# First expert block: rows selected by TensorE instead of gathered from DRAM

## What was changed

The 64 rows of block 0 are selected by a product: `HOT0` holds a one where a token's rank for expert 0 is the row's number, and TensorE multiplies the normed rows by it, which gives the block already transposed. Half of the chunks are made ahead of the list, half behind it, in place of some idle products and of the transposes. Block 0 is not gathered any more; its copies out read the new banks, and its staging copies name slot 0 directly, with no look at the list. The store of the normed rows moves ahead of the load of expert 3, the load of expert 2 waits for the last of the new products, and the three projection loads move behind the expert layer.

```diff
+        TURN_ACT, TURN_DVE = (0, 4, 1, 5), (2, 6, 3, 7)
+        HOT0 = tmp[:, 0, 0:NB * ROWS].rearrange("p (b r) -> p b r", b=NB)
...
+            ts(sm[:, 0, 0:NB], CH[:, :, 0], -float(MAX_ITEMS * ROWS), float(MAX_ITEMS * ROWS), ALU.mult, ALU.add)
...
             tt(A[:, 0:64], rank, m1, ALU.mult)
+            tt(sm[:, 1, 0:NB], sm[:, 0, 0:NB], b3(rank)[:, :, 0], ALU.add)
             link(tt(B[:, 0:64], rank, m2, ALU.mult))
+            tt(HOT0, io128[:, 0:ROWS].unsqueeze(1).to_broadcast([P, NB, ROWS]),
+               sm[:, 1, 0:NB].unsqueeze(2).to_broadcast([P, NB, ROWS]), ALU.is_equal).then_inc(M("idx"), 1)
...
                 load(1)
+                sp.wait_ge(sem("xn"), NB * (2 * layer + 2))
+                sp.dma_start(xn_dram.rearrange("(b p) f -> p b f", p=P), XN).then_inc(sem("rows_out"), 16)
                 landed(0)
                 if layer == 0:
                     sp.wait_ge(*full("mod", 5))
                 load(3)
                 landed(1)
-                sp.wait_ge(sem("xn"), NB * (2 * layer + 2))
-                sp.dma_start(xn_dram.rearrange("(b p) f -> p b f", p=P), XN).then_inc(sem("rows_out"), 16)
                 sp.wait_ge(sem("rows_out"), 16 * layer + 16)
+                sp.wait_ge(M("tx_up"), 1)
                 load(2)
                 sp.wait_ge(sem("items"), layer + 1)
-                if layer == 0:
-
-                    sp.dma_start(W1L, io["rwkv_w1"][0].rearrange("(c p) f -> p c f", p=P)).then_inc(sem("lora_in"), 16)
-                    sp.dma_start(A1L, io["rwkv_a1"][0].rearrange("(c p) f -> p c f", p=P)).then_inc(sem("lora_in"), 16)
-                    sp.dma_start(G1L, io["rwkv_g1"][0].rearrange("(c p) f -> p c f", p=P)).then_inc(sem("lora_in"), 16)
...
             moe(0)
+            sp.dma_start(W1L, io["rwkv_w1"][0].rearrange("(c p) f -> p c f", p=P)).then_inc(sem("lora_in"), 16)
+            sp.dma_start(A1L, io["rwkv_a1"][0].rearrange("(c p) f -> p c f", p=P)).then_inc(sem("lora_in"), 16)
+            sp.dma_start(G1L, io["rwkv_g1"][0].rearrange("(c p) f -> p c f", p=P)).then_inc(sem("lora_in"), 16)
...
-                for k in range(4):
+                for k in range(1, 4):
                     gather(k % 2, k, peeled=True)
...
                 act.wait_ge(sem("rest_out"), 16)
-                stage_up(0, expert(0))
-                turned(0, 1)
+                stage_up(0)
+                turned(0)
+                act.wait_ge(sem("items"), layer + 1)
+                pairs_of = act.value_load(CN[0:1, 0:1], min_val=NEXP // 2, max_val=MAX_ITEMS // 2)
...
                 stage_up(1, expert(1))
-                stage_down(0, expert(0))
+                stage_down(0)
...
-                stage_up(0, expert(0))
-                turned(0, 1)
+                v.wait_ge(sem("rest_out"), 16)
+                stage_up(0)
+                turned(0, 1, 7)
...
                 out = open_bank(pe, "list", layer)
                 pe.wait_ge(*free("lbias", layer + 1))
-                keep_warm(bank("lbias", layer), 3)
+                pe.wait_ge(*free("logit", layer + 1))
+                keep_warm(bank("lbias", layer), 1)
+
+                def first_rows(out, chunks):
+                    for k, c in enumerate(chunks):
+                        for b in range(NB):
+                            last = mm(out[:, k * ROWS:(k + 1) * ROWS], XN[:, b, c * P:(c + 1) * P], HOT0[:, b, :],
+                                      start=(b == 0), stop=(b == NB - 1))
+                    return last
+
+                pe.wait_ge(M("idx"), 1)
+                pe.wait_ge(sem("xn"), NB * (2 * layer + 2))
+                first_rows(PS[:, 6, :], TURN_ACT)
                 pe.wait_ge(sem("hot"), layer + 1)
                 for k in range(8):
                     last = mm(out[:, 0:MAX_ITEMS], HOTR[:, k, :], HOTI[:, k, :], start=(k == 0), stop=(k == 7))
                 last.then_inc(filled["list"], 1)
+                first_rows(PS[:, 7, :], TURN_DVE).then_inc(M("tx_up"), 1)
...
-                keep_warm(PS[:, 5, :], 5)
-                turn(0, 16)
-                pair(lambda d: d, [32, 16], first=True)
+                pair(lambda d: d, [16, 16], first=True)
```

More of the change, by code:

```diff
@@ L886, in moe @@
                 halves = xn_dram.rearrange("s (h f) -> (s h) f", h=2)
-                gathered = gp.alloc_register(f"gathered{layer}")
+                gathered = [gp.alloc_register(f"gathered{layer}{n}") for n in range(2)]
                 indexed = [gp.alloc_register(f"indexed{layer}{n}") for n in range(2)]
@@ L891, in gather @@
                 def gather(n, k, peeled=False):
-                    if not peeled or k >= 2:
-                        gp.wait_ge(M(f"xg_in{n}"), 16 if peeled else gathered)
+                    if not peeled or k == 3:
+                        gp.wait_ge(M(f"xg_in{n}"), 16 if peeled else gathered[n])
                     gp.tensor_copy(IDX[:, n:n + 1], LI[:, k:k + 1] if peeled else LI[:, bass.ds(k, 1)]
@@ L902, in gather @@
                         gp.reg_add(taken[n], taken[n], 4)
-                    elif k >= 2:
+                    elif k == 3:
                         gp.wait_ge(M("tx_up"), 2 * k - 3)
@@ L925, in moe @@
                     gp.reg_mov(scaled[n], 2 * n + 6)
-                gp.reg_mov(gathered, 16)
+                for n in range(2):
+                    gp.reg_mov(gathered[n], 16 * n)
                 with gp.Fori(0, pairs_of - 2) as i:
-                    gp.reg_add(gathered, gathered, 16)
                     for n in range(2):
+                        gp.reg_add(gathered[n], gathered[n], 16)
                         gather(n, i * 2 + n + 4)
@@ L936, in moe @@
                     gp.wait_ge(M(f"row_out{n}"), pairs_of * 32)
-                gp.reg_add(gathered, gathered, 16)
+                for n in range(2):
+                    gp.reg_add(gathered[n], gathered[n], 16)
                 gp.wait_ge(sem("rows_out"), 16 * layer + 16)
                 for n in range(2):
-                    gp.wait_ge(M(f"xg_in{n}"), gathered)
+                    gp.wait_ge(M(f"xg_in{n}"), gathered[n])
                 for b in range(NB):
@@ L1136, in moe @@
                                          ).then_inc(sem("xn"), 1)
[L1137 to L1142, removed]
                 step = {d: act.alloc_register(f"act_step{layer}_{d}") for d in (0, 2, 3, 4, 5)}
@@ L1145, in moe, with stage_up @@
                 counted = lambda d: step[d]
[L1147 to L1153, removed]
+                def stage_up(n, e=None):
+                    act.wait_ge(sem("landed"), layer * NEXP + 1 if e is None else e)
+                    slot = expert_slots[:, 0, UP_DVE:UP] if e is None else \
+                        expert_slots[:, bass.ds((e + 3) % SLOTS, 1), UP_DVE:UP]
+                    nc.scalar.copy(up_stage[n][:, UP_DVE:UP], slot).then_inc(M("staged_a"), 1)
@@ L1155, in stage_down @@
+                def stage_down(n, e=None, downs=None):
                     if downs is not None:
                         act.wait_ge(M("down"), downs)
[L1157 to L1166, removed]
+                    slot = expert_slots[:, 0, UP + DOWN_DVE:EXPW] if e is None else \
+                        expert_slots[:, bass.ds((e + 3) % SLOTS, 1), UP + DOWN_DVE:EXPW]
+                    nc.scalar.copy(down_stage[n][:, DOWN_DVE:2048], slot).then_inc(M("staged_a"), 1)
@@ L1167, in turned @@
+                def turned(n, turns=None):
+                    if turns is None:
+                        act.wait_ge(*full("list", layer + 1))
+                    else:
+                        act.wait_ge(M("tx_up"), turns)
+                    for k, c in enumerate(TURN_ACT):
+                        ps = PS[:, 6, k * ROWS:(k + 1) * ROWS] if turns is None else PS[:, n, k * ROWS:(k + 1) * ROWS]
+                        last = nc.scalar.activation(XgT[:, n, c, :], ps, ACT.Identity,
                                                     bias=MOD[:, L, c:c + 1], scale=MOD[:, L, 8 + c:9 + c])
@@ L1189, in moe, with expert @@
                 act.wait_ge(sem("rest_out"), 16)
-                stage_up(0, expert(0))
-                turned(0, 1)
+                stage_up(0)
+                turned(0)
+                act.wait_ge(sem("items"), layer + 1)
+                pairs_of = act.value_load(CN[0:1, 0:1], min_val=NEXP // 2, max_val=MAX_ITEMS // 2)
+                def expert(k):
+                    return act.value_load(CN[0:1, bass.ds(k + 8, 1)], min_val=layer * NEXP + 1,
+                                        max_val=layer * NEXP + NEXP)
                 stage_up(1, expert(1))
-                stage_down(0, expert(0))
+                stage_down(0)
                 pair(lambda d: d, 0, first=True)
@@ L1603, in moe @@
                 route(v, link, layer, M, mod)
-                pairs_of = v.value_load(CN[0:1, 0:1], min_val=NEXP // 2, max_val=MAX_ITEMS // 2)
                 def expert(k):
@@ L1612, in moe, with stage_up, stage_down, turned @@
                 counted = lambda d: step[d]
```

(31 more changed lines are left out.)

## The program it belongs to

```python
def _moe(h, router_w, router_b, w1, w3, w2):
    B, S, D = h.shape                     # 1, 512, 1024
    t = h.reshape(-1, D)
    n_tok = t.shape[0]
    s = jax.nn.sigmoid(t.astype(jnp.float32) @ router_w.astype(jnp.float32))
    sel = (s + router_b.astype(jnp.float32)).reshape(n_tok, N_EXPERT_GROUPS, EXPERTS_PER_GROUP)
    group_score = jnp.sum(lax.top_k(sel, TOP_K)[0], axis=-1)
    g_idx = jnp.argmax(group_score, axis=-1)
    in_group = sel[jnp.arange(n_tok), g_idx]
    _, local = lax.top_k(in_group, TOP_K)
    e_idx = g_idx[:, None] * EXPERTS_PER_GROUP + local
    wts = jnp.take_along_axis(s, e_idx, axis=1)
    wts = wts / jnp.sum(wts, axis=-1, keepdims=True)
    gates = jnp.sum(jax.nn.one_hot(e_idx, N_EXPERTS, dtype=jnp.float32) * wts[..., None], axis=1)
    gates = gates.astype(t.dtype)
    y = jnp.zeros_like(t)
    for e in range(N_EXPERTS):            # w1, w3: 1024 x 256, w2: 256 x 1024
        hid = jax.nn.silu(t @ w1[e]) * (t @ w3[e])
        y = y + gates[:, e:e + 1] * (hid @ w2[e])
    return y.reshape(B, S, D)

def reference(...):
    ...
        h = _rmsnorm(x) * (1 + scale) + shift
        x = x + gate * _moe(h, router_w, router_b, moe_w1[layer], moe_w3[layer], moe_w2[layer])
    return _rmsnorm(x) * final_norm_g
```

## Where the time went without the edit

| | |
|---|---|
| time, median of 3 runs | 1379.61 us (1375.94 to 1379.90) |
| the profiled execution | 1375.57 us, span 1373.8 us |
| mean granted TensorE clock | 0.946 of full speed |
| TensorE busy | 1231.2 us, 90% of the span |
| VectorE, ScalarE, GpSimd busy | 839.2, 477.3, 325.0 us |
| chain that ended last | TensorE 74%, VectorE 11%, DMA 8%, issue 3% |
| in it, DMA of the normed rows to DRAM | 2% |
| DMA | 234.77 MB, mean 171 GB/s |

### One profiled run, no edit

One profiled execution on the slowest core, in us unless ns is written; L12 is line 12 of the kernel. 1 busy time (PEld: TensorE's weight loads), 2 busy tenths in 40 slices (PEclk: granted clock), 3 DMA queues, 4 the chain that ended last, 5 costly groups with the idle time before them and its releaser, 6 DMA issues.

```text
span 1373.8 us, 24782 instructions
## 1 busy us (share of the span) xinstructions
PE 1231.2 (90%) x9304; PEld 828.1 (60%) x9304; DVE 839.2 (61%) x1616; ACT 477.3 (35%) x974; POOL 325.0 (24%) x388
## 2 busy tenths in 40 slices
PE   2989999999699999699999699999999997899980
PEld 2478867747355454484854388888888555455540
DVE  5578575484367564879325667777774425466654
ACT  4000126203165562201028544444443102466541
POOL 1000019100133333100001343444443000333433
PEclk9899899899699999899999799999999998999995
DMA  9677666482998994411110000000001405999955
GB/s 365 213 245 285 211 236 218 135 294 93 322 373 310 377 324 139 160 62 62 62 61 0 31 3 2 22 2 2 2 3 63 154 0 197 316 379 382 378 156 196
DMA packets 125163, 234.77 MB, mean 171 GB/s; under 512 B 9376, under 2 KB 77168, under 8 KB 125072
## 3 DMA queue, kind: packets, MB, share of 16 engines
q1 hardware_dynamic: 114144, 199.89, 41.9%
q0 software_dynamic: 10752, 33.56, 7.0%
q10 hardware_dynamic: 176, 0.05, 0.0%
HBM read 210.42 MB, written 23.07 MB: 170 GB/s over the span
## 4 chain that ended last, share of the span: by engine, by line
PE 74%; DVE 11%; DMA 8%; issue 3%; ACT 2%; POOL 1%; SPq 1%; DVEq 0%; POOLq 0%; ACTq 0%
PE PS L2142 14%; PE PS L2287 12%; PE PS L2108 8%; PE PS L2305 6%; PE PS L2063 5%; PE PS L2486 2%; PE PS L2468 2%; DMA xn_rows<-arena 2%; PE PS L2036 2%; PE PS L2437 2%; PE PS L2275 2%; PE PS L2374 2%; DMA arena<-in_moe_w 2%; DMA arena<-in_ada_w 2%; DVE arena L1367 2%
## 5 line engine op out<-in xcount | busy, mean ns | idle before, releaser
L2287 PE MATMUL PS<-WR,arena 128*64 128x256 f32 x1536 | 180.5, 389 | 5.2 <-ACT arena L1166 4.5
L2287 PEld LDWEIGHTS PS<-WR,arena 128*64 128x64 f32 x1536 | 108.8, 139 | 61.4 <-ACT arena L1166 6.4
L2142 PE MATMUL PS<-WR,arena 128*128 128x256 f32 x480 | 112.0, 395 | 4.2 <-DVE arena L1788 4.2
L2108 PE MATMUL PS<-WR,arena 128*128 128x512 f32 x256 | 112.6, 596 | 0.0
L2142 PEld LDWEIGHTS PS<-WR,arena 128*128 128x128 f32 x480 | 94.7, 199 | 20.1 <-DVE arena L1788 3.2
L1367 DVE SCALAR_TENSOR_TENSOR arena<-arena,cact 128x1024 f32<-128x1024 f32 x77 | 99.2, 1288 | 12.5 <-DMA arena<-in_ada_w 6.7
L1617 DVE COPY WR<-arena 128x2560 f32 x48 | 71.9, 1498 | 38.7 <-issue 29.3
L2305 PE MATMUL PS<-W,arena 128*64 128x512 f32 x384 | 92.9, 604 | 0.9 <-DVE arena L1643 0.9
L917 POOL DMA_DIRECT2D expert_rows<-arena x96 | 52.0, 541 | 156.9 <-DVE arena L1651 152.6
L2063 PE MATMUL PS<-arena,WR 128*128 128x512 f32 x192 | 86.1, 605 | 1.1 <-DVE arena L1454 1.1
L1150 ACT COPY WR<-arena 128x1536 f32 x48 | 71.0, 1480 | 42.4 <-issue 27.7
(11 more groups left out here) (370 smaller groups left out, 2262.1 us busy)
## 6 DMA issues: line engine op xcount, KB each, us to landing
arena<-in_moe_w SPq DMA_DIRECT2D x96, 1024.0 KB, 12.8
arena<-in_ada_w SPq DMA_DIRECT2D x82, 512.0 KB, 4.6
expert_rows<-arena POOLq DMA_DIRECT2D x96, 128.0 KB, 5.4
WR<-in_rwkv_w_rkv SPq DMA_DIRECT2D x6, 2048.0 KB, 7.8
WR<-in_mix_w_in SPq DMA_DIRECT2D x5, 2048.0 KB, 9.9
WR<-in_mix_w_out SPq DMA_DIRECT2D x2, 2048.0 KB, 7.9
expert_rows<-arena SPq DMA_DIRECT2D x1, 4096.0 KB, 14.3
xn_rows<-arena SPq DMA_DIRECT2D x2, 2048.0 KB, 13.8
```

Source lines behind the costliest of these rows:

```text
L2108: last = mm(out, HT[:, c, b * P:(b + 1) * P], WR[:, (first_tile + half) % 2, c, :], start=(c == 0), stop=(c == KC - 1))
L2142: last = mm(out[:, n * 256:n * 256 + 256], left, right, start=(c == 0), stop=(c == 3))
L2287: last = mm(PS[rows2[h], 2 + n, 0:2 * P].rearrange("p (m f) -> p m f", m=2), XgT[:, n, c, :], w[:, :, c, cols(h)], start=(c == 0), stop=(c ...
```

## On the chip

Run time stayed within half a per cent, up by 0.25%.

The changed kernel takes 1383.24 us (median) beside 1379.61 us: a ratio of 1.0025, 95% interval 1.0015 to 1.0035. It is slower, by 3.6 us, where 10 us less had been forecast. Its profiled execution took 1382.11 us, with a span of 1380.5 us.

What follows compares the result with a forecast made beforehand. Neither expert layer was taken to wait for arithmetic at its start, but for the normed rows' round trip through DRAM, with TensorE busy afterwards. 1379.6 less 7 (first layer) and 3 (second) gave about 1370 us, range 1362 to 1377.

Steps and rivals of the forecast that it cites:

- if the clock rises on the way, as I expect: Selector products, both layers: with TensorE's clock rising, first up product near 361 and 1180 us, 10 and 3.5 us earlier.
- The trip through DRAM: Before the first layer's first up product: store 14.24 us, gather 7.10 us; the change removes this for block 0.
- time won at the start should mostly last: Both expert layers: TensorE almost without a gap after the first up product, so 7 and 3 us are kept.
- gains less than TensorE does: First layer: expert 2's load waits for the last selector product, so the weight stream gains less; 7 of 10 us kept.
- The strongest way to the other side: Clock low through all 64 records: second layer loses 3 to 5 us, first gains nothing, about 1384 us; slower: 0.05.

## Afterwards

### Why the prediction was wrong

**The main cause.** Times in a layer are counted from its rank products, TensorE's first products there, from which the ranks are worked out. Selecting the first block's rows takes two sets of 16 f32 products, 7.09 and 7.07 us, with a list of 3.57 us between them, all at the 1.2 GHz level of TensorE's clock. The load of expert 2, whose slot lies over the rows that the products read, waits for the last of them: in the second layer it goes out 22.0 us after the rank products, where it was 11.35. The DMA engines move only 100 GB/s in the 10 us before, and 219 GB/s from 1185 to 1195 us, while the next load waits for expert 2's to land; from there the weights run at 379 GB/s, as they did before the change (380), so the hole is not made up. The second layer's last up product comes 179.45 us after the rank products instead of 166.95: 12.5 us lost, against 2.9 won in the first layer. With the change's order of transfers alone, and no such products, the kernel took 1371.52 us (0.9941 of before): the products, with the waits that they bring, cost 11.7 us and turned a gain of 8 into a loss of 3.6. That it is their length which holds up the weights is shown in the second layer: with a quarter of them there, which leaves tokens 128 to 511 out of the block, the load goes out at 13.1 us and the last up product comes at 169.7, where the order of transfers alone gives 168.6.

**The first step that failed: "if the clock rises on the way, as I expect".** The sum put the two records of each of the 32 products at 7.8 to 14.5 us in all, and its forecast of the first up product, near 361 us, leaves some 11 us for them (from 347 us, less 1 to 2 us for the list and 1.3 for the copies). They took 14.2 us, all at the low price, and the list 3.57 us instead of 1 to 2. In the second layer the first up product came 0.9 us later than before and not 3.5 earlier. The granted clock was 0.50 for all 17.3 us, with TensorE busy throughout. I had seen the clock rise from 0.50 to 1.00 during idle products near 358 us of the old trace, and took these products for the same. The old trace also shows the opposite, just ahead of the first layer's rank products, during records of one column with a weight load each (us; busy us and records of PE, PEld, DVE, ACT, POOL; granted clock, DMA share, GB/s):

```profile
336.00:338.00 2.00, 2.00 (x20) 2.00 (x19) 1.61 (x5) 2.00 (x3) 0.00 (x0) 1.00 1.07 395
338.00:340.00 2.00, 2.00 (x12) 2.00 (x13) 1.83 (x9) 2.00 (x3) 0.00 (x0) 0.56 0.57 221
340.00:342.00 2.00, 2.00 (x10) 2.00 (x10) 1.73 (x9) 0.38 (x1) 0.00 (x0) 0.50 0.00 0
```

TensorE was busy without a gap, and the clock fell from 1.00 to 0.50. So it did with idle products put ahead of the selector products in the second layer: the clock stood at 1.00 when they began, behind 1.35 us without work, and was at 0.50 within 2 us. The Trainium skill, page "TensorE: Matmul & The Clock Gate", section "What's actually happening", says that "the default state is throttled, and activity releases the throttle". Here 17.3 us of busy TensorE did not release it, and the measurement decides. Why the clock stayed low is open, since no run varied the shape of these products.

**The trip through DRAM was priced as one piece.** I took the store's 14.24 us and the gather's 7.10 as what the products save. But the store was long because it stood behind a load of 3 MB; issued ahead of that load, in the changed kernel, it landed in 7.7 and 7.9 us. With the transfers reordered and block 0 still gathered, the first up product starts 21.9 and 21.3 us after the rank products, while the selected rows give 23.16 in both layers. The part of the change that I hardly counted wins 8 us by itself, and the part that I did count was slower than what it replaced.

**The second step that failed, and the larger one: "time won at the start should mostly last".** TensorE had almost no gap in the second layer before, and I read that as its being the only limit. The same stretch had DMA at 380 GB/s (columns as above):

```profile
1214.00:1244.00 30.00, 30.00 (x221) 15.85 (x220) 20.61 (x41) 17.84 (x31) 10.58 (x18) 1.00 1.07 380
```

Both were full, and ScalarE waited only 4.1 us for weights in the layer. The kernel before with nothing changed but the second layer's load of expert 2 held back, from 11.35 to 17.7 us after the rank products, took 1384.09 us; its last up product came 8.1 us later although its first came 3.3 us earlier. With a quarter of the selector products the first up product started 8 us earlier than before, and the last still came 2.7 us later. I had written that the stream of weights "gains less than TensorE does" and charged 3 us for it in the first layer and nothing in the second. There it cost most: the first up product is 0.9 us late and the last one 12.5, so 11.6 us are lost between them, of which the sum had nothing.

**What was right.** The strongest way to the other side was a clock that stays low through all 64 records, with late weights, and about 1384 us. That is the mechanism, and it was given too small a chance. That the time agrees within 1 us is in part luck: this rival put 3 to 5 us on the second layer, which lost 12.5, and no gain on the first, which kept 2.9. The first layer's start came 5.1 us earlier and kept 2.9 of them, with the sign as forecast, where 10 and 7 were put down.

**What the traces do not settle.** The two layers add to 12.5 - 2.9 = 9.6 us, the spans differ by 6.7 and the medians by 3.6. 2.6 us of the difference lie between the layers (637.40 us from the first layer's last up product to the second's rank products before, 634.80 after); with the order of transfers alone that stretch took 637.83, so the shorter one is not put down to the change. The profiled execution of the kernel before, 1375.57 us, was also 4 us under its median. So the sizes in single traces are good to some 3 us, and the price of 11.7 us is taken from medians. In the first layer no run shortened the products, so that its share of the price, 3.7 us by the traces, is theirs is not shown. How much of it would be left at a high clock stays open, since no run could hold the clock through the products.

### What to carry to other kernels

When a transfer looks long in the chain, see what stands ahead of it in its queue before replacing it with arithmetic: here moving one store, with three small loads, won 8 us, and the products that replaced the gather lost them. When two resources are full in the same stretch, ask of every new wait which of the two streams it holds up; here a load held back by 6.35 us, in a stream of weights that ran at 380 GB/s, ended the layer 8.1 us later, although the first product started earlier. Price small matrix products at the low clock unless the trace shows the clock high through products of the same shape.

### What was not expected of the hardware

TensorE, busy without a gap for 17.3 us on f32 products of 64 columns, each record with a weight load of its own, was granted 0.50 of its clock throughout, in both layers. When such products began at 1.00, behind 1.35 us without work, they were at 0.50 within 2 us, at 0.22 us a record; and in the kernel before, 48 records of one column, each with a weight load, took the clock from 1.00 to 0.50 between 336 and 342 us with TensorE busy all the time. A record took 0.22 us at the low clock with 64 columns and with 32: no time was saved by making the product narrower.
